# A two-layer diffusion backbone: plain fp32 products in place of three fp32r products each, one ring of 16 weight slots, and modulation vectors computed near their use

## The chip, the cores and the metric

The kernel runs on one core of one Trainium2 chip. The metric is the device time of one execution in microseconds (us). The kernel before took 2959.55 us in the median of three runs (2956.56 to 2964.95).

The profile calls the engines PE (TensorE's matmuls), PEld (its weight loads), DVE (VectorE), ACT (ScalarE), POOL (GpSimd) and SP (SyncE, which here only issues DMAs). A "product" below is one matmul of the algorithm: up to 128 rows of contraction, 128 or 80 tokens, up to 512 columns of weights.

## The reference, cut to what matters

Two layers work on 640 tokens (512 latent, 128 context) of width 1024. Every vector that shifts, scales or gates comes from a modulation: `mod = SiLU(cond) @ w_mod + b_mod`, for two conditions (`c` for latent tokens, `c_ctx` for context tokens), six vectors of 1024 per layer.

```python
def trunk_layer(x, mod, lp, lam_init, ctx):
    shift1, scale1, gate1, shift2, scale2, gate2 = jnp.split(mod, 6, axis=-1)
    h = rms_norm(x, lp["g_norm1"]) * (1 + scale1) + shift1
    mixed, ctx_t = token_mixing(h, lp, lam_init, ctx)
    x = x + gate1 * mixed
    h = rms_norm(x, lp["g_norm2"]) * (1 + scale2) + shift2
    x = x + gate2 * expert_choice_ffn(h, ...)
```

`token_mixing` projects `h` with one matrix of 2464 columns into four mixers (D latent attention, A differential, B neighbourhood, C windowed), runs their attention, projects each output to 1024 columns (`w_branch`), multiplies by sigmoid gates `h @ w_gate` (4096 columns), sums, and projects with `w_out`. `expert_choice_ffn` routes with a softmax over 16 experts; each expert takes its best 80 tokens (64 latent, 16 context) through gate, up and down matrices of 1024 x 1024 (a SwiGLU) and adds the weighted result back. All of it is fp32.

## The kernel before

**Weights.** All large weights come from HBM in chunks of 128 x 1024 fp32 (512 KB; narrower ones for the input projection), issued by SP into a ring of slots (`fill`, `matrix`). In the modulation and the dense part there are 8 slots, in the expert part 16. Their order is fixed by numbers (`chunk_no`, `plan_ring`).

**Products of three.** A large product is not one matmul. ACT writes the upper part of a weight chunk as fp32r (`split_high`, L1039), DVE subtracts it from the chunk to get the lower part (`split_low` L1346, in the expert loop `chunk_low` L1732). Activations are kept as an upper and a lower part too (`hT`, `oT`, `xeT`, `hidT`, `w_r2`; ACT at L1042, DVE at L1351). `three` then issues upper x upper (L465), upper activation x lower weight (L466), lower activation x upper weight (L467) into one bank. PE waits on `low_dve` before it touches a chunk. The small products of the attention (scores L813, values L841, query projection L742, keys L792) take plain fp32 operands, and so do the two matmuls of `mod_tail` (L656).

**Stages, in order.** (1) Modulation: all 12 vectors, 96 chunks of `w_mod`, before anything else of PE; `mod_rows` multiplies, `mod_evac` and `mod_tail` fold the parts and the bias, POOL stores the rows in DRAM (`mod_store`), later they are read back broadcast over the partitions (`mod_in`). (2) Per layer: norm and transposes (`norm_turn`, L624) woven with the D tiles, projections Aq and Akv, then attention units with dense tiles placed between scores, transposes and values by a plan (`plan_steps`, `between`), then `w_out` and the second norm. (3) The router's logits (L922 turns them back), a softmax, a top-k on DVE (it ends before L943), the gather of the first experts' rows (L953). (4) The expert loop: per expert 24 chunks, up, next gate, down, each 16 products. (5) Between the layers POOL waits for the last scatter, reloads `x` and broadcasts the modulation rows. (6) Final norm.

Of the kernel before, what the change touches and what calls it, by code (L numbers as in the profile page):

```python
# [31 lines left out]
KC = 2  # L32
NQ = KD // KC
RING = 8
HIGH = 4
RING_E = 16
HIGH_E = 8
SLOT_E = [8, 9, 10, 11, 12, 0, 1, 2, 3, 4, 5, 6, 7, 13, 14, 15]
N_MOD = 6 * D // NW
CH_MOD = NQ * N_MOD * L  # L40
# [6 lines left out]
N_CHUNKS = CH_MOD + L * CH_LAYER  # L47
# [116 lines left out]
def plan_uses():  # L164
# [6 lines left out]
    for x in order:  # L171
# [13 lines left out]
        by = "dve" if x[0] == "oT" or (x[0] == "dense" and x[1][0] == "B") else "act"  # L185
# [7 lines left out]
    seq = [x for step in AT for slot in step for x in slot if x[0] == "dense"] + [x for x in TAIL if x[0] == "dense"]  # L193
    lows, rest = {}, []
    for i, x in enumerate(seq):
        if x[2] == T - 1:
            c = CHUNK0[x[1]] + x[3] + HIGH
            if i + 2 < len(seq):
                lows.setdefault(seq[i + 2], []).append(c)
            else:  # L200
                rest.append(c)
    return use, at, before, freed, full, n, lows, rest


USE, USE_BANK, BEFORE, FREED, FULL, N_USE, LOWS_AFTER, LOWS_END = plan_uses()
# [7 lines left out]
def chunk_no(l, c):  # L213

    return CH_MOD + l * CH_LAYER + c


def width_of(g):

    c = (g - CH_MOD) % CH_LAYER  # L220
    if CH_MOD <= g < N_CHUNKS:
        for pc in STREAM:
            if pc[0] == "W" and CHUNK0[pc] <= c < CHUNK0[pc] + NQ:
                return W_IN[pc[1]][1]
    return NW


def plan_ring():


    slot, fills, free, hslot, hfree = [], [], [], [], []
    count, last, hlast = [0] * RING_E, [None] * RING_E, [None] * HIGH_E
    for g in range(N_CHUNKS):
        e = (g - CH_MOD) % CH_LAYER - CH_DENSE if g >= CH_MOD else -1
        a, h = (SLOT_E[e % RING_E], e % HIGH_E) if e >= 0 else (g % RING, g % HIGH)
        count[a] += 1
        slot.append(a)
        fills.append(count[a])
        free.append(None if last[a] is None else last[a] + 1)
        hslot.append(h)  # L240
        hfree.append(None if hlast[h] is None else hlast[h] + 1)
        last[a] = hlast[h] = g
    return slot, fills, free, hslot, hfree


SLOT, FILLS, SLOT_FREE, HSLOT, HIGH_FREE = plan_ring()
LOOP_FILLS = 2 * CH_EXP // RING_E


# [1819 lines left out]
```

## Time and profile before

| what | value |
|---|---|
| median of 3 runs | 2959.55 us (2956.56 to 2964.95) |
| the profiled execution's own time | 2957.3 us |
| its span in the profile | 2955.4 us |
| mean granted TensorE clock | 0.963 |
| busy: PE, PEld | 2677.4, 1913.4 us |
| busy: DVE, ACT, POOL | 1970.5, 1587.2, 469.1 us |
| moved by DMA | 593.75 MB, mean 201 GB/s |
| a 512 KB chunk, median from issue to landing | 3.8 us (`w_gate`) to 6.9 us (`w_e_up`), `w_mod` 6.4 us |

A matmul's row in the profile shows a duration that runs to its modelled end, while the next one has already started. What a matmul costs in a dense stream is therefore the distance between the starts of two neighbours, not its duration. "x4 1.46" in a timeline row is four instructions in a row that span 1.46 us together, the last one's full duration included. A row by stage gives the stretch, its length, then for PE, PEld, DVE, ACT and POOL the busy time (and the number of instructions), then the granted TensorE clock, the mean busy share of the DMA engines and GB/s. Some matmul records are missing from a trace, a few in a hundred.

### The profile page before, as it was taken

Reading aid. Unit: us, or ns where it says so; the run is one execution under the profiler, and the core shown is the slowest. Engines: PE = TensorE matmul, PEld = TensorE weight load, DVE = VectorE, ACT = ScalarE, POOL = GpSimd, SP = SyncE. Lnnn points to the kernel's source line nnn. Section 1 sums busy time; section 2 is a strip of 40 time slices with the busy share of each in tenths; the row PEclk is TensorE's granted clock in tenths of the full one; section 3 lists DMA queues with packets and bytes.
Section 4 is the critical chain, followed back from the end, with each engine's and each line's share of the span. In section 5 each row is a group of like instructions: output and inputs, shape, how many; then the busy total and the mean of one; then the engine's idle time right before and its main releaser. Section 6 shows DMA issues by size and latency. Waiting matters only on the chain.

```text
span 2955.4 us, 40730 instructions
## 1 busy us (share of the span) xinstructions
PE 2677.4 (91%) x13616; PEld 1913.4 (65%) x13616; DVE 1970.5 (67%) x3045; ACT 1587.2 (54%) x2302; POOL 469.1 (16%) x363
## 2 busy tenths in 40 slices
PE   7889999999995899999979999998999499999994
PEld 1267777777774566666648777787777366666662
DVE  7873366444436799999966346643434699999994
ACT  6743444333323677777753444433422287777773
POOL 1103000221210122121211100031122112211211
PEclk9989999999997899999999999999999699999997
DMA  9932111121333799999982211121124399999994
GB/s 360 380 123 57 39 40 43 43 67 41 119 136 121 278 384 377 380 374 388 376 291 78 74 33 37 36 79 36 59 101 163 109 369 379 385 372 377 386 379 167
DMA packets 191304, 593.75 MB, mean 201 GB/s; under 512 B 23752, under 2 KB 33798, under 8 KB 191174
## 3 DMA queue, kind: packets, MB, share of 16 engines
q1 hardware_dynamic: 171638, 527.66, 48.2%
q0 software_dynamic: 19536, 64.38, 7.4%
q8 instruction: 79, 1.29, 0.2%
q14 instruction: 51, 0.42, 0.0%
HBM read 566.73 MB, written 25.23 MB: 200 GB/s over the span
## 4 chain that ended last, share of the span: by engine, by line
PE 78%; DVE 8%; issue 5%; ACT 5%; DMA 3%; SPq 0%; POOL 0%; ACTq 0%; DVEq 0%; POOLq 0%
PE bank L465 21%; PE bank L467 20%; PE bank L466 20%; PE bank L841 4%; PE bank L813 4%; PE bank L831 2%; DVE low L1346 2%; DMA ring<-in_w_mod 2%; ACT high L1039 2%; PE bank L953 1%; DVE st L1591 1%; PE bank L990 1%; DVE sigr L1521 1%; DVE att L1426 1%; PE bank L624 1%
## 5 line engine op out<-in xcount | busy, mean ns | idle before, releaser
L1039 ACT ACTIVATE high<-ring 128x1024 fp32r<-128x1024 f32 (+1 forms) x1008 | 1056.3, 1052 | 416.1 <-PE bank L467 368.6
L1732 DVE TENSOR_TENSOR low<-ring,high 128x1024 fp32r<-128x1024 f32 x736 | 880.0, 1220 | 73.3 <-ACT high L1039 70.9
L465 PE MATMUL bank<-high,hT_high 128*128 128x512 f32 (+2 forms) x1280 | 521.1, 407 | 25.5 <-ACT sigr L1108 13.5
L466 PE MATMUL bank<-low,hT_high 128*128 128x512 f32 (+2 forms) x1280 | 486.0, 380 | 0.0
L467 PE MATMUL bank<-high,hT_low 128*128 128x512 f32 (+2 forms) x1280 | 484.1, 378 | 0.0
L465 PE MATMUL bank<-high,xeT_high 128*80 128x512 f32 x1056 | 419.0, 397 | 5.6 <-issue 3.5
L467 PE MATMUL bank<-high,xeT_low 128*80 128x512 f32 x1056 | 416.6, 394 | 0.0
L466 PE MATMUL bank<-low,xeT_high 128*80 128x512 f32 x1056 | 416.4, 394 | 0.0
L1346 DVE TENSOR_TENSOR low<-ring,high 128x1024 fp32r<-128x1024 f32 (+2 forms) x272 | 322.4, 1208 | 132.2 <-ACT high L1039 131.3
L1209 ACT ACTIVATE att<-bank,st 128x640 f32<-128x640 f32 (+3 forms) x200 | 136.5, 683 | 348.6 <-DVE st L1596 254.0
L465 PEld LDWEIGHTS bank<-high,hT_high 128*128 128x128 f32 x1280 | 243.4, 190 | 79.1 <-ACT sigr L1108 18.1
L467 PEld LDWEIGHTS bank<-high,hT_low 128*128 128x128 f32 x1280 | 242.8, 190 | 47.7
L466 PEld LDWEIGHTS bank<-low,hT_high 128*128 128x128 f32 x1280 | 244.0, 191 | 32.3
L465 PEld LDWEIGHTS bank<-high,xeT_high 128*80 128x80 f32 x1056 | 156.7, 148 | 90.3 <-issue 5.1
L467 PEld LDWEIGHTS bank<-high,xeT_low 128*80 128x80 f32 x1056 | 156.6, 148 | 87.5 <-issue 1.1
L1591 DVE TENSOR_REDUCE st<-bank 128x1 f32<-128x640 f32 (+3 forms) x200 | 136.5, 683 | 114.0 <-PE bank L813 111.8
L466 PEld LDWEIGHTS bank<-low,xeT_high 128*80 128x80 f32 x1056 | 157.1, 149 | 82.9 <-issue 0.7
L465 PE MATMUL bank<-high,hidT_high 128*80 128x512 f32 x480 | 190.1, 396 | 8.9 <-DVE hidT_low L1351 8.9
L1991 POOL DMA_INDIRECT x_resid<-oTr,idx_s x32 | 81.1, 2535 | 682.7 <-DVE oTr L1707 625.4
L466 PE MATMUL bank<-low,hidT_high 128*80 128x512 f32 x480 | 189.0, 394 | 0.0
L467 PE MATMUL bank<-high,hidT_low 128*80 128x512 f32 x480 | 188.7, 393 | 0.0
L1982 POOL DMA_INDIRECT U<-x_normed,idx_g x32 | 135.6, 4236 | 329.6 <-issue 97.4
(240 smaller groups left out, 3280.2 us busy)
## 6 DMA issues: line engine op xcount, KB each, us to landing
ring<-in_w_e_gate SPq DMA_DIRECT2D x256, 512.0 KB, 6.0
ring<-in_w_e_up SPq DMA_DIRECT2D x256, 512.0 KB, 6.9
ring<-in_w_e_down SPq DMA_DIRECT2D x256, 512.0 KB, 6.2
ring<-in_w_mod SPq DMA_DIRECT2D x96, 512.0 KB, 6.4
ring<-in_w_gate SPq DMA_DIRECT2D x64, 512.0 KB, 3.8
ring<-in_w_in SPq DMA_DIRECT2D x24, 512.0 KB, 4.4
ring<-in_w_branch SPq DMA_DIRECT2D x16, 512.0 KB, 4.1
ring<-in_w_out SPq DMA_DIRECT2D x16, 512.0 KB, 4.6
```

Of the source, the lines that this page charges most:

```text
L465: nc.tensor.matmul(out, lhs[0], rhs_high, start=start, stop=False)
L466: nc.tensor.matmul(out, lhs[0], rhs_low, start=False, stop=False)
L467: return nc.tensor.matmul(out, lhs[1], rhs_high, start=False, stop=stop)
L813: ins = mm(ps[p % 2][:, col:col + w], qT[r0:r0 + rn, b, un["m"] * P:(un["m"] + 1) * P], kT[r0:r0 + rn, b, a:a + w], start=True, stop=True)
L841: ins = mm(bank(6, P, P + HD), probT[:, ui % 2, i * P:(i + 1) * P], v_src(un, kb), start=(i == 0), stop=(i == len(un["kb"]) - 1))
L1039: A(high[:, HSLOT[g], :, 0:w], ring[:, SLOT[g], :, 0:w], ACT.Copy).then_inc(high_done, 1)
L1209: A(prob[:, p % 4, 0:w], ps[p % 2][:, 0:w], ACT.Exp, bias=negm[:, p % 8:p % 8 + 1], scale=SCALE[un["br"]], accum_out=sm[:, p % 8:p % 8 + 1 ...
L1346: V.tensor_tensor(low[:, SLOT[g], :, 0:w], ring[:, SLOT[g], :, 0:w], high[:, HSLOT[g], :, 0:w].bitcast(F32), ALU.subtract).then_inc(low_dv ...
L1591: then(V.tensor_reduce(mx[:, c8:c8 + 1], S[:, 0:w], AX.X, ALU.max))
L1732: V.tensor_tensor(low[:, SLOT[ahead], :, :], ring[:, SLOT[ahead], :, :], high[:, HSLOT[ahead], :, :].bitcast(F32), ALU.subtract).then_inc( ...
L1982: pool.indirect_dma_start(out=xe[0:CAP, b, :], out_offset=None, in_=xn_dram, in_offset=bass.IndirectOffsetOnAxis(ap=idx_g[:, b, 0:1], axis ...
L1991: pool.indirect_dma_start(out=x_dram, out_offset=bass.IndirectOffsetOnAxis(ap=idx_s[:, e, 0:1], axis=0), in_=ybuf[0:CAP, e, :], in_offset= ...
```

## The change

1. `three` is gone. Each product is one call of `matmul` with plain fp32 operands, read straight from the ring and from one copy of the activations. The upper and lower parts, their buffers and the instructions that made them (L1039, L1346, L1732, L1351 and their like) are gone; ACT alone copies transposed activations out of PSUM.
2. The ring has 16 slots throughout, and PE waits on the DMA's own semaphore (`ring_in`).
3. The 12 modulation vectors have buffers of their own (free parts of `U`, `M`, `sigr`) and are computed in four places: five at the front (three before the first norm, two woven with the first D tiles), four in layer 0 between the logits and the experts, two around the turn to layer 1 (one before its norm, one woven), one between logits and experts of layer 1. The bias comes in as a matmul of one row (`ones`), which starts each vector.

```diff
-RING = 8
-RING_E = 16
+RING = 16
+VECTORS = [(0, 1), (0, 0), (0, 2), (0, 4), (0, 3),
+           (1, 1), (1, 0), (0, 5), (1, 2),
+           (1, 4), (1, 3), (1, 5)]
+MOD_PLACE = {"front": range(0, 5), ("gap", 0): range(5, 9), "turn": range(9, 11), ("gap", 1): range(11, 12)}
...
-        def three(out, lhs, rhs_high, rhs_low, start, stop):
-            nc.tensor.matmul(out, lhs[0], rhs_high, start=start, stop=False)
-            nc.tensor.matmul(out, lhs[0], rhs_low, start=False, stop=False)
-            return nc.tensor.matmul(out, lhs[1], rhs_high, start=False, stop=stop)
...
 # SP, layer 0: where the chunks of w_mod are issued
+            for n in (0, 1):
+                mod_fills(n)
...
+                        if l == 0 and i == "D":
+                            mod_fills(MOD_NO[0, 2])
+                            small_loads()
+                            mod_fills(MOD_NO[0, 4])
+                        if l == 0 and i == "Aq":
+                            mod_fills(MOD_NO[0, 3])
...
+                sp.wait_ge(x_new, T * (l + 1))
+                for j in range(2):
+                    mod_fill(MOD_PLACE["gap", l][0] * KD + j)
+                sp.wait_ge(xn_ready, T * (2 * l + 2))
+                for j in range(2, KD * len(MOD_PLACE["gap", l])):
+                    mod_fill(MOD_PLACE["gap", l][0] * KD + j)
...
 # PE
+            def mod_chunk(c):
+                n, k = divmod(c, KD)
+                if k == 0:
+                    ...
+                    for h in range(2):
+                        mm(bank(MOD_BANKS[n][h])[0:2, :], ones[r:r + 1, :], b_row[n % 2][:, h * NW:(h + 1) * NW], start=True, stop=False)
+                pe.wait_ge(mod_full[MOD_SLOT[c]], 16 * MOD_FILLS[c])
+                for h in range(2):
+                    ins = mm(bank(MOD_BANKS[n][h])[0:2, :], csf[:, k, :], mod_slot[MOD_SLOT[c]][:, h * NW:(h + 1) * NW],
+                             start=False, stop=(k == KD - 1))
+                ins.then_inc(mod_used, 1)
...
-                        ins = three(bank_use(r, 0, w), [t[:, kk, m * P:(m + 1) * P] for t in left],
-                                    high[:, HSLOT[g], k, 0:w], low[:, SLOT[g], k, 0:w], kk == 0, kk == n - 1)
+                        ins = mm(bank_use(r, 0, w), left[:, kk, m * P:(m + 1) * P], ring[:, SLOT[g], k, 0:w],
+                                 start=(kk == 0), stop=(kk == n - 1))
...
+                n0 = MOD_PLACE["gap", l][0]
+                mod_chunks(n0, 0, 6)
                 pe.wait_ge(aff_ready, l + 1)
...
+                mod_chunks(n0, 6, KD)
+                for n in MOD_PLACE["gap", l][1:3]:
+                    mod_chunks(n, 0, KD)
                 pe.wait_ge(top_ready, l + 1)
...
+                for n in MOD_PLACE["gap", l][3:]:
+                    mod_chunks(n, 0, KD)
                 pe.wait_ge(topT_ready, l + 1)
+                pe.wait_ge(mod_ev, MOD_PLACE["gap", l][-1] + 1)
...
-                        split_done(g + k, i)
+                        ring_in(g + k, i)
                         for half in range(2):
-                            ins = three(bank(first + half)[0:CAP, :], stat(k), high[:, HSLOT[g + k], half, :],
-                                        low[:, SLOT[g + k], half, :], k == 0, k == KD - 1)
+                            ins = mm(bank(first + half)[0:CAP, :], stat(k), ring[:, SLOT[g + k], half, :], start=(k == 0), stop=(k == KD - 1))
...
 # ACT: one vector leaves PSUM; the buffer modsum is free when the one before is stored
+            def mod_evac(n):
+                act.wait_ge(mod_used, KD * (n + 1))
+                if n:
+                    act.wait_ge(mod_out, 16 * n)
```

How PE's order moves at the front. Before, PE begins with the modulation; these rows are the end of its first vector (`high` and `low` are the two parts of a weight chunk, `csT` the conditions in parts, `pair_sum` the matmul that folds parts and bias).

```order
61 L644 MATMUL bank<-high,csT 4x512
62 L643 MATMUL bank<-low,csT 2x512
63 L644 MATMUL bank<-high,csT 4x512
64 L656 MATMUL bank<-U,pair_sum 2x512 x2
65 L644 MATMUL bank<-high,csT 4x512
```

That goes on for 12 vectors. Now PE begins like this (`ones` is the bias row's matmul, `U,csf` a chunk's two products, L643 the transposes of the normed tokens, `ring,hT` a D tile).

```order
1 L662 MATMUL bank<-mod_box,ones 2x512 x2
2 L665 MATMUL bank<-U,csf 2x512 x16
3 L662 MATMUL bank<-mod_box,ones 2x512 x2
4 L665 MATMUL bank<-U,csf 2x512 x16
5 L662 MATMUL bank<-mod_box,ones 2x512 x2
6 L665 MATMUL bank<-U,csf 2x512 x16
7 L643 MATMUL bank<-ident,att 128x128 x16
8 L662 MATMUL bank<-mod_box,ones 2x512 x2
9 L665 MATMUL bank<-U,csf 2x512 x8
10 L723 MATMUL bank<-ring,hT 128x416 x8
```

Three vectors stand ahead of the first transposes, and four chunks ahead of each of the first four D tiles. A D tile was 24 matmuls of three kinds and is 8.

Between router and experts of layer 0, PE before (L922 turns the logits, L940 the softmax, L943 and L944 the top-k's result, L953 the gathered rows of expert 0):

```order
3122 L922 MATMUL bank<-ident,sigr 128x16 x2
3123 L940 MATMUL bank<-ident,lg 16x128 x5
3124 L943 MATMUL bank<-ident,sigr 80x16
3125 L944 MATMUL bank<-ident,sigr 80x16
3126 L953 MATMUL bank<-ident,U 128x80 x8
```

and now (the same five are L942, L961, L967, L968 and L977):

```order
670 L942 MATMUL bank<-ident,sigr 128x16 x2
671 L662 MATMUL bank<-mod_box,ones 2x512 x2
...
675 L961 MATMUL bank<-ident,lg 16x128 x5
...
687 L665 MATMUL bank<-M,csf 2x512 x4
688 L967 MATMUL bank<-ident,sigr 80x16
689 L968 MATMUL bank<-ident,sigr 80x16
...
694 L665 MATMUL bank<-U,csf 2x512 x4
695 L977 MATMUL bank<-ident,U 128x80 x8
```

Six chunks stand between logits and softmax, 18 between softmax and top-k, 8 behind the top-k: 32 chunks in three places where PE had nothing.

## Rows read from the trace of the kernel before

**Rows 1.** Busy time by stage: engines, granted clock, DMA share, GB/s.

```profile
0.00:172.70 172.70, 131.85 (x432) 32.53 (x432) 134.14 (x133) 120.05 (x135) 19.18 (x41) 0.90 0.94 350
258.00:845.00 587.00, 553.27 (x3126) 443.00 (x3125) 273.60 (x658) 225.04 (x467) 75.93 (x63) 0.99 0.18 57
933.40:974.60 41.20, 3.45 (x17) 2.27 (x18) 31.33 (x69) 9.92 (x12) 5.33 (x2) 0.54 0.06 16
974.60:1534.80 560.20, 554.02 (x2552) 356.91 (x2550) 514.05 (x550) 435.73 (x475) 103.59 (x29) 1.00 1.00 370
```

**Rows 2.** Start of the run: engine, line, operation (columns: start us, us).

```profile
6.55 0.31 ACT L1047 ACTIVATE csf<-cT 128x8 f32<-128x8 f32 x2 [4.51 <-DMA mask_sw<-in_k_mask_sw]
11.47 0.58 PE L644 MATMUL bank<-high,csT 128*4 128x512 f32 x1 [11.47 <-DVE low L1346]
```

**Rows 3.** Expert loop, PE in time: 16 matmuls in a row.

```profile
1199.97 0.39 PE L466 MATMUL bank<-low,xeT_high 128*80 128x512 f32 x1
...
1203.43 0.39 PE L466 MATMUL bank<-low,xeT_high 128*80 128x512 f32 x1
```

**Rows 4.** Dense part, PE in time: 23 matmuls in a row.

```profile
875.16 0.40 PE L465 MATMUL bank<-high,hT_high 128*128 128x512 f32 x1
...
880.30 0.40 PE L466 MATMUL bank<-low,hT_high 128*128 128x512 f32 x1
```

**Rows 5.** Plain fp32 matmuls: in time, and durations min/median/max with counts.

```profile
224.00 1.46 PE L742 MATMUL bank<-M 128*128 128x384 f32 x4
158.49 1.87 PE L656 MATMUL bank<-U,pair_sum 5*2 5x512 f32 x4
L742 PE MATMUL bank<-M x40: 484/486/488, 224.0 to 1635.8; 128*128 128x384 f32 x40
L656 PE MATMUL bank<-U,pair_sum x48: 586/587/1056, 39.0 to 167.6; 5*2 5x512 f32 x48
```

**Rows 6.** Counts of products by shape (the first matmul of each three).

```profile
L465 PE MATMUL bank<-high,hT_high 128*128 128x512 f32 x1040 | 443.3, 426 | 25.4 <-ACT sigr L1108 13.5 <-DVE low L1346 6.2 <-ACT U L1100 4.8
L465 PE MATMUL bank<-high,xeT_high 128*80 128x512 f32 x1056 | 419.0, 397 | 5.6 <-issue 3.5 <-DVE xeT_low L1351 2.1
L465 PE MATMUL bank<-high,hidT_high 128*80 128x512 f32 x480 | 190.1, 396 | 8.9 <-DVE hidT_low L1351 8.9
L465 PE MATMUL bank<-high,oT_high 128*128 128x512 f32 x160 | 68.7, 429 | 7.0 <-DVE sigr L1521 5.8 <-ACT sigr L1108 1.2
L465 PE MATMUL bank<-high,hT_high 128*128 128x256 f32 x160 | 47.8, 298 | 0.2
L465 PE MATMUL bank<-high,hT_high 128*128 128x416 f32 x80 | 30.0, 375 | 0.0
```

**Rows 7.** PE between router and experts of layer 0, and at the turn.

```profile
940.49 1.24 PE L940 MATMUL bank<-ident,lg 128*16 128x128 f32 x5 [6.88 <-DVE lg L1676]
962.46 0.24 PE L943 MATMUL bank<-ident,sigr 16*80 16x16 f32 x1 [20.73 <-DVE sigr L1689]
971.86 1.30 PE L953 MATMUL bank<-ident,U 80*128 80x80 f32 x8 [9.09 <-DMA U<-x_normed,idx_g]
1553.95 1.94 PE L624 MATMUL bank<-ident,att 128*128 128x128 f32 x8 [19.04 <-DVE att L1428]
```

**Rows 8.** Who PE waited for in the whole run: us in total, times, longest.

```profile
PE bank L465 <- ACT sigr L1108: 14.7, 16, 1.4
PE bank L841 <- issue: 14.0, 20, 1.6
PE bank L813 <- ACT att L1177: 9.8, 16, 1.3
PE bank L624 <- DVE hT_low L1351: 9.5, 4, 4.4
PE bank L465 <- DVE hidT_low L1351: 8.9, 28, 0.3
PE bank L465 <- DVE low L1346: 6.2, 2, 3.3
```

More of the change, by code:

```diff
@@ L184, in plan_uses @@
             open_at = None
-        by = "dve" if x[0] == "oT" or (x[0] == "dense" and x[1][0] == "B") else "act"
+        by = "dve" if x[0] == "dense" and x[1][0] == "B" else "act"
         n[by] += 1
@@ L192, in plan_uses @@
             full[r] = ("full", n["full"])
[L193 to L205, printed above, removed]
+    return use, at, before, freed, full, n
+USE, USE_BANK, BEFORE, FREED, FULL, N_USE = plan_uses()
 def count_of(*key):
@@ L228, in plan_ring @@
 def plan_ring():
[L231 to L242, printed above, removed]
@@ L243, in plan_ring @@
-    return slot, fills, free, hslot, hfree
-SLOT, FILLS, SLOT_FREE, HSLOT, HIGH_FREE = plan_ring()
-LOOP_FILLS = 2 * CH_EXP // RING_E
+    slot = [g % RING for g in range(N_CHUNKS)]
+    fills = [g // RING + 1 for g in range(N_CHUNKS)]
+    free = [None if g < RING else g - RING + 1 for g in range(N_CHUNKS)]
+    return slot, fills, free
+SLOT, FILLS, SLOT_FREE = plan_ring()
+LOOP_FILLS = 2 * CH_EXP // RING
+VECTORS = [(0, 1), (0, 0), (0, 2), (0, 4), (0, 3),
+           (1, 1), (1, 0), (0, 5), (1, 2),
+           (1, 4), (1, 3), (1, 5)]
@@ new lines, with plan_mods @@
+MOD_NO = {v: n for n, v in enumerate(VECTORS)}
+MOD_BANKS = [(4, 6), (0, 1), (4, 6), (4, 6), (4, 6), (0, 5), (4, 7), (0, 5), (4, 7), (2, 3), (4, 6), (0, 5)]
+GAINS = [n for n, (_, s) in enumerate(VECTORS) if s in (1, 4)]
+MOD_PLACE = {"front": range(0, 5), ("gap", 0): range(5, 9), "turn": range(9, 11), ("gap", 1): range(11, 12)}
+MOD_SLOTS = ["U0", "U1", "U2", "U3", "U4", "U5", "U6", "S0", "M0", "M1", "M2"]
+def plan_mods():
+    slot, fills, free = [], [], []
+    count, last = {}, {}
+    order = {"front": ["U0", "U1", "U2", "U3", "U4", "U5", "U6"], "turn": ["U0", "U1", "U2", "U3", "U4", "U5", "U6"]}
+    for place, vectors in MOD_PLACE.items():
+        last = {}
+        names = order.get(place, ["U5", "U6", "M0", "M1", "M2"])
+        for i in range(KD * len(vectors)):
+            if place == "turn":
+                name = "S0" if i == 2 else names[(i - (i > 2)) % len(names)]
+            else:
+                name = names[i % len(names)]
+            count[name] = count.get(name, 0) + 1
+            slot.append(name)
+            fills.append(count[name])
+            free.append(None if name not in last else last[name] + 1)
+            last[name] = len(slot) - 1
+    return slot, fills, free
@@ L666, in _, with mod_chunks @@
+            def mod_chunks(n, a, b):
+                for k in range(a, b):
+                    mod_chunk(n * KD + k)
+            for n in range(3):
+                mod_chunks(n, 0, KD)
+            pe.wait_ge(mod_ev, 2)
             for l in range(L):
@@ L1557, in between @@
                                 gate_mul(pc[1], m)
-                            for c in LOWS_AFTER.get(("dense", pc, m, kq), []):
-                                split_low(chunk_no(l, c))
-                        elif what == "oT":
-                            turn_o_low(*x)
                         elif what == "on":
```

580 lines of the change are left out of this document (209 added, 371 removed).

## The prediction

> **What bounds the kernel now.** I read four things in this order. First the busy time by stage [rows 1]. In the expert loop of layer 0 (974.6 to 1534.8) PE is busy for 554.02 of 560.20 us, at the full clock, and the DMA engines' share is 1.00 with 370 GB/s: two resources are full at once. In the attention part (258 to 845) PE is busy for 553.27 of 587.00 us and the DMA share is 0.18: only PE is full. In the first 172.7 us the DMA share is 0.94, and between router and experts (933.4 to 974.6) PE works for 3.45 of 41.20 us. So PE sets the time nearly everywhere, save in the modulation stage and at three short chains.
>
> Second, what a product costs PE. In the loop 16 matmuls in a row start between 1199.97 and 1203.43 [rows 3]: 3.46/15 = 0.2307 us each, 0.692 for the three that make a product. In the dense part 23 start between 875.16 and 880.30 [rows 4]: 5.14/22 = 0.2336, 0.701 for three. Third, what a plain fp32 matmul costs, since the kernel has some [rows 5]. The code calls L742 twice per token tile, 5 tiles, 2 layers: 20 calls, and the trace has 40 matmuls. So each plain call becomes two instructions. Four of them span 1.46 us with 0.486 for the last: (1.46 - 0.486)/3 = 0.325 us for 384 columns. L656, with 512 columns, gives (1.87 - 0.587)/3 = 0.428. Fourth, the list of PE's waits [rows 8], to see what else could give way.
>
> **The change, part by part.**
>
> *Products.* By L656 a plain product of 512 columns costs 2 x 0.428 = 0.856 us; by L742, scaled with its columns, 2 x 0.325 x 512/384 = 0.867. L742 has full 128 x 128 weights like the dense part, L656 has 2 columns of weights but the right width. I take 0.857, near L656, since the difference is in rounding of the starts, and keep 0.867 as the far end. The counts [rows 6]: 1056 + 480 = 1536 expert products of 512 columns, and in the dense part 1040 + 160 of 512, 160 of 256 and 80 of 416, which is 1200 + 80 + 65 = 1345 in units of 512. Experts: 1536 x (0.857 - 0.692) = 253 us. Dense: 1345 x (0.857 - 0.701) = 210. The router's 80 small products are 128 columns wide and add about 3 (by the same ratio). Together +466 us. Nothing hides it: it is PE's own time where PE is busy for 94 to 99% [rows 1].
>
> In the expert loop, what bounded beside PE stops to bound. Its rate before is 560.2/16 = 35.0 us an expert, after 35.0 + 48 x 0.165 = 42.9, and the same bytes then need only 35.0/42.9 = 0.82 of the DMA engines. So no second limit adds to it.
>
> *The conversions on ACT and DVE* (upper and lower parts) go. They were beside PE's work, so their time counts only where PE waited for it: 9.5 us for L1351 at the transposes, 8.9 for `hidT_low`, 6.2 for L1346 [rows 8], 24.6 us together, gone but for the ACT copy that stays. The other three rows there (ACT L1108, the values L841, ACT L1177, together 38.5 us) are waits for engines that get lighter while PE's filler between the attention's steps gets longer; I take half, 19. That is -44 us; the ends are 0 and -63.
>
> *Modulation, front.* Before, the first transposes of tokens start at 172.7 (the end of the first stage in [rows 1]). After, three vectors stand before them. A vector is 8 chunks of two products and one pair for the bias, 9 x 2 x 0.856 = 15.4 us. The conditions are ready at 6.55 + 0.31 [rows 2], so PE can start at 7; PE's first matmuls ran slow (0.58 us instead of the 0.40 of [rows 3]), and the stage had a granted clock of 0.90 [rows 1], so I add 2: 7 + 46.2 + 2 = 55. Two other things could end later. Supply: a chunk is 0.524 MB, at the stage's 350 GB/s 1.50 us, under the 1.71 that PE needs, so the first 16 chunks and the five loads of x (2.6 MB, 7.5 us) are there by 4 + 24 + 7.5 = 36, when PE is at its 15th. The chain of the norm: the second vector ends at 55 - 15.4 = 39.6, then copy, store, broadcast back and two DVE passes, which is the turn's chain of 19.04 us [rows 7] without its scatter and with no reload of x; I take three quarters, 14: 54. So I take 57 for the first transposes, 116 us earlier than before.
>
> *Modulation, woven.* Two vectors in layer 0 and one in layer 1 stand between D tiles, where PE had no hole to speak of: 3 x 15.4 = +46.
>
> *Modulation between router and experts, layer 0.* PE had 41.2 us here with three waits: 6.88 for the softmax, 20.73 for the top-k, 9.09 for the gathered rows [rows 7]. Now 6 chunks and a bias pair (7 x 1.71 = 12.0) stand in the first, 18 chunks and two bias pairs (34.2) in the second, 8 chunks and one (15.4) in the third. Each is longer than its wait, so the sum of the three counts: 61.6, plus about 3.7 for the transposes around them and 1.5 for the last copy out of PSUM, which PE now waits for. 66.8 - 41.2 = +26. This is also the place where a wait is added with something behind it: PE's `mod_ev` wait stands before the transposes of expert 0's rows, and behind it the whole expert loop. ACT copies a vector out only after the one before is stored, and that store stands behind the two gathers on POOL; these are issued when the top-k is through, 15 us earlier, so I cost it at nothing more.
>
> *Layer 1.* One vector: 12.0 instead of 6.88 in the first wait, the rest under the top-k: +5. *The turn.* 15.4 us of vector lie in a wait of 19.04 [rows 7]; five of its chunks are only asked for when the last expert is done, at 1.50 us each and some 4 us for the first: about 12 + 4 us, still under it. I take +1 for the shared transfers. The end of the program stays.
>
> **The sum**, against the span: 2955.4 + 466 - 44 - 116 + 46 + 26 + 5 + 1 = 3339. The profiled execution's own time is 1.9 us above its span, and the median of the runs 2.3 above that: 3343 us, 13% slower.
>
> **The rivals.**
>
> *The four passes cost as much as fp32r passes.* Each stream of 512 columns in a large product takes 0.2307 or 0.2336 us here, not 0.214 (half of L656's 0.428). If the reason lies in the operands (128-partition weights and a ring slot as the moving side), a plain product pays it too: 4 x 0.2307 - 0.692 = 0.231 in the loop, 0.234 in the dense part, so 1536 x 0.231 + 1345 x 0.234 = 670 instead of 463 us. Time 3343 + 207 = 3550. For it: no plain matmul with both 512 columns and full weights is in the trace. Against: L742 has full weights and runs at 0.325 for 384 columns, which is L656's rate to 1.5%. Chance 0.06.
> The Trainium skill, "FP8 and Floating Point Precision" (TensorE Precision Notes), counts a true fp32 product as four passes of the array, all pairings of upper and lower part. Against the three passes here that would be a ratio of 4/3 for the same pass; the trace's two double-length instructions agree with the four, and its 0.857/0.692 = 1.24 says that the passes are shorter than those of today.
>
> *Late modulation chunks.* In the gap five slots feed PE. If a chunk took 12 us from its free slot to landing because the ring's refill shares the queue, a chunk would come every 2.4 us instead of 1.71: 32 x 0.7 = 22 us; the same in the D tiles of layer 0 (16 chunks, 11 us) and a late front or turn (15 and 10 us) give 58: 3401. For it: in the first stage the DMA engines were 0.94 busy. Against: in the gap they stood at 0.06 [rows 1]. Chance 0.14.
>
> *The other side: a plain large product is one instruction of 0.428 us.* If the pair that L742 shows were a matter of its shape or of how it was built, a product would be 0.428 in place of 0.692 or 0.701. The experts would then stay at the DMA's 35.0 us each, the dense part would gain 1345 x 0.273 = 367, and the time be 2959.6 - 367 - 44 - 116 + 46 + 32 = 2511. The change pays from the point where a product costs less than 0.69 + (44 + 116 - 46 - 32)/2881 = 0.72 us. Against it: the 40 instructions for 20 calls, and the same doubling in L656 (12 vectors, two halves, 48 instructions). Chance 0.02.
>
> **How the numbers follow.** The forecast has 0.78, the rivals 0.06, 0.14 and 0.02. Its own range: the waits give +44 or -19, the price of a product up to +29 (2881 x 0.010), the front and gap 15 either way. The range is 3285 to 3420; it takes in the late chunks and leaves out the other two and the corners of the first. What a measurement of this kernel can tell from no change is about 0.3%, 9 us. All cases but one are far above: slower 0.97, within 0.3% 0.01, faster 0.02.
>
> **What the profile after would show.** Matmuls at L995 and L723 twice as many as products, with starts 0.428 us apart; 0.46 would speak for the first rival. First L643 near 57 us. An expert in 43 us at a DMA share near 0.8. 67 us between the logits of layer 0 and the first expert, 46 in layer 1. Waits for L1351 and L1346 gone, the ACT and DVE busy time halved or less. The prediction is wrong if the starts are 0.46 or more apart, if PE's waits for `mod_box` or the chunks of `w_mod` exceed 30 us, or if the loop is still tied to the DMA.

## The result: 3331 us, 12.5% slower, and the profile after

The changed kernel takes 3331.25 us (median of four runs, 3330.73 to 3333.09), beside 2959.62 us of the kernel before on the same chip. The ratio is 1.1255, with a 95% interval of 1.1235 to 1.1274. The forecast was 3343 us, in a range of 3285 to 3420. The likeliest case came; some of its terms were off in both directions, and the sections below show which.

The page's head. PE's busy time rose by 518 us; that of DVE fell from 1970.5 to 679.0, and that of ACT from 1587.2 to 561.0 us.

```profile
span 3329.3 us, 30010 instructions
PE 3195.4 (96%) x10560; PEld 1451.3 (44%) x10560; DVE 679.0 (20%) x1797; ACT 561.0 (17%) x1291; POOL 309.3 (9%) x359
```

The stages of the kernel after, layer 0 and the first part of layer 1 (columns as in [rows 1]): front, projections woven with vectors (the "D stage"), attention, `w_out` with the second norm and logits, router to experts, experts, turn, D stage of layer 1; then router to experts of layer 1.

```profile
0.00:61.50 61.50, 53.17 (x108) 9.12 (x108) 2.90 (x6) 6.33 (x11) 12.44 (x19) 0.94 0.92 334
61.50:203.60 142.10, 135.29 (x417) 65.50 (x416) 32.93 (x91) 31.18 (x76) 31.45 (x46) 0.96 0.43 145
203.60:850.20 646.60, 626.73 (x2597) 352.22 (x2598) 204.79 (x593) 174.18 (x410) 58.12 (x61) 1.00 0.16 51
850.20:939.30 89.10, 88.29 (x326) 46.75 (x324) 27.79 (x36) 19.61 (x42) 10.31 (x17) 1.00 0.46 163
939.30:1007.10 67.80, 66.02 (x161) 12.79 (x161) 21.42 (x60) 6.53 (x13) 10.80 (x11) 0.97 0.69 228
1007.10:1683.70 676.60, 676.60 (x1784) 247.21 (x1784) 44.36 (x107) 42.16 (x95) 34.36 (x29) 1.00 0.91 307
1683.70:1710.80 27.10, 15.75 (x38) 2.93 (x37) 4.08 (x5) 5.12 (x9) 6.75 (x11) 0.84 0.97 365
1710.80:1834.10 123.30, 119.90 (x380) 63.27 (x380) 33.74 (x91) 27.94 (x69) 30.66 (x45) 0.95 0.32 107
...
2569.40:2612.90 43.50, 19.95 (x53) 4.81 (x53) 21.27 (x59) 3.57 (x7) 2.50 (x3) 0.73 0.20 60
```

Three stages of the kernel before that [rows 1] does not have: D stage, `w_out` with norm and logits, turn.

```profile
172.70:261.70 89.00, 85.87 (x463) 74.75 (x463) 48.89 (x112) 35.40 (x79) 23.93 (x40) 0.97 0.20 65
845.20:933.40 88.20, 77.65 (x446) 64.19 (x444) 45.99 (x62) 25.55 (x48) 13.17 (x20) 0.94 0.53 190
...
1534.80:1554.00 19.20, 0.17 (x2) 0.08 (x2) 4.08 (x5) 4.17 (x7) 6.25 (x10) 0.57 0.62 185
```

Side by side, in us. "Forecast" is the prediction's price of a product (0.857 in place of 0.692 or 0.701) times the stage's products, plus its terms for the vectors. A dense product here counts by its columns: 92.5 units of 512 in the D stage, 500 in the attention, 80 in `w_out`.

| stage | before | after | change | forecast, without waits |
|---|---|---|---|---|
| front | 172.7 | 61.5 | -111.2 | -116 |
| D stage, layer 0 | 89.0 | 142.1 | +53.1 | 14.4 + 30.8 = +45 |
| attention, layer 0 / 1 | 583.5 / 582.7 | 646.6 / 646.7 | +63.1 / +64.0 | +78 each |
| `w_out`, norm, logits | 88.2 / 89.6 | 89.1 / 88.6 | +0.9 / -1.0 | +14 each |
| router to experts | 41.2 / 41.0 | 67.8 / 43.5 | +26.6 / +2.5 | +26 / +5 |
| experts | 560.2 / 561 | 676.6 / 678.5 | +116.4 / +117.5 | +127 each |
| turn | 19.2 | 27.1 | +7.9 | +1 |
| D stage, layer 1 | 89.6 | 123.3 | +33.7 | 14.4 + 15.4 = +30 |

The price of a product, to be set beside [rows 3 to 5]: 27 matmuls in a row in the expert loop, 30 in the dense part of the kernel after.

```profile
1199.71 11.75 PE L995 MATMUL bank<-ring,U 128*80 128x512 f32 x27
...
1211.86 0.59 PE L995 MATMUL bank<-ring,U 128*80 128x512 f32 x1
```

```profile
879.43 13.04 PE L925 MATMUL bank<-ring,hT 128*128 128x512 f32 x30
```

(11.75 - 0.59)/26 = 0.429 us, and (13.04 - 0.60)/29 = 0.429: a plain product of 512 columns costs 0.858 us whatever its weights are (80 or 128 columns), and the counts by shape, which answer to [rows 6], have two instructions for each:

```profile
L995 PE MATMUL bank<-ring,U 128*80 128x512 f32 x3072 | 1331.1, 593 | 1.1 <-ACT U L1056 1.1
L723 PE MATMUL bank<-ring,hT 128*128 128x512 f32 x1760 | 818.8, 600 | 13.7 <-ACT sigr L1116 9.8 <-ACT U L1108 2.8 <-ACT oTr L1194 0.8
```

The 3072 are 2 x (1056 + 480). What PE waited for in the kernel after, to be set beside [rows 8]:

```profile
PE bank L643 <- DVE att L1375: 17.5, 5, 11.4
PE bank L967 <- DVE sigr L1585: 17.2, 1, 17.2
PE bank L723 <- ACT sigr L1116: 10.9, 16, 1.1
PE bank L861 <- issue: 8.9, 20, 0.5
PE bank L833 <- ACT att L1187: 7.6, 16, 0.5
PE bank L662 <- DMA mod_box<-in_b_mod: 7.3, 2, 5.7
```

The waits for lower parts are gone. Those of the attention are still there, as often as before (16, 20, 16 times) and shorter: 14.7, 14.0, 9.8 us became 10.9, 8.9, 7.6. The 17.2 us are the top-k of layer 1, where [rows 7] had 20.73 in layer 0; in layer 0 it is now covered. New is the wait for the bias row, 7.3 us in two waits: the longer, 5.7 us, lies ahead of PE's first matmul, which came at 11.47 in the kernel before; the other is 1.6 us, in the front. 11.4 of the first row's 17.5 us are the turn.

### The profile page after: what moved, and what is told of

Same layout as the page of the kernel before. It is cut to its first block, busy times and chain, and to the rows that moved or that the text cites. A ratio compares the mean times of both kernels' runs of the same rounds, so it can differ in the third digit from the quotient of the medians.

```text
span 3329.3 us, 30010 instructions
## 1 busy us (share of the span) xinstructions
PE 3195.4 (96%) x10560; PEld 1451.3 (44%) x10560; DVE 679.0 (20%) x1797; ACT 561.0 (17%) x1291; POOL 309.3 (9%) x359
## 4 chain that ended last, share of the span: by engine, by line
PE 93%; DVE 2%; DMA 2%; ACT 1%; issue 1%; SPq 0%; POOL 0%; DVEq 0%; POOLq 0%; ACTq 0%
PE bank L995 40%; PE bank L723 31%; PE bank L665 4%; PE bank L925 4%; PE bank L861 4%; PE bank L833 4%; PE bank L851 2%; PE bank L643 1%; PE bank L662 1%; PE bank L977 1%; PE bank L1016 1%; DMA att<-x_resid 1%; DMA x_resid<-oTr,idx_s 0%; PE bank L948 0%; PE bank L758 0%
## 5 line engine op out<-in xcount | busy, mean ns | idle before, releaser
L995 PE MATMUL bank<-ring,U 128*80 128x512 f32 x3072 | 1331.1, 593 | 1.1 <-ACT U L1056 1.1
L723 PE MATMUL bank<-ring,hT 128*128 128x512 f32 (+2 forms) x2240 | 952.2, 563 | 13.7 <-ACT sigr L1116 9.8
L995 PEld LDWEIGHTS bank<-ring,U 128*80 128x80 f32 x3072 | 456.2, 150 | 825.0 <-issue 823.5
L723 PEld LDWEIGHTS bank<-ring,hT 128*128 128x128 f32 x2240 | 398.9, 190 | 349.5 <-issue 312.5
L1056 ACT ACTIVATE U<-bank 128x320 f32<-128x320 f32 x128 | 49.1, 435 | 1035.7 <-PE bank L1016 551.8
L723 PE MATMUL bank<-ring,oTr 128*128 128x512 f32 x320 | 148.2, 599 | 1.2 <-ACT sigr L1116 1.2
L833 PE MATMUL bank<-att 32*128 32x128 f32 (+6 forms) x976 | 134.5, 356 | 11.1 <-ACT att L1187 7.6
L665 PE MATMUL bank<-U,csf 128*2 128x512 f32 x292 | 141.0, 636 | 1.0 <-DMA U<-in_w_mod 1.0
L925 PE MATMUL bank<-ring,hT 128*128 128x512 f32 x320 | 138.3, 592 | 0.0
L861 PE MATMUL bank<-U,att 128*128 128x64 f32 x720 | 98.8, 273 | 1.0 <-issue 1.0
L851 PE MATMUL bank<-ident,att 128*128 128x128 f32 x624 | 94.4, 273 | 0.0
```

What stands on the lines that cost most here:

```text
L665: ins = mm(bank(MOD_BANKS[n][h])[0:2, :], csf[:, k, :], mod_slot[MOD_SLOT[c]][:, h * NW:(h + 1) * NW], start=False, stop=(k == KD - 1))
L723: ins = mm(bank_use(r, 0, w), left[:, kk, m * P:(m + 1) * P], ring[:, SLOT[g], k, 0:w], start=(kk == 0), stop=(kk == n - 1))
L833: ins = mm(ps[p % 2][:, col:col + w], qT[r0:r0 + rn, b, un["m"] * P:(un["m"] + 1) * P], kT[r0:r0 + rn, b, a:a + w], start=True, stop=True)
L851: ins = tr(dst, prob[:, un["passes"][0] % 4, i * P:(i + 1) * P], ident[:, :])
L861: ins = mm(bank(6, P, P + HD), probT[:, ui % 2, i * P:(i + 1) * P], v_src(un, kb), start=(i == 0), stop=(i == len(un["kb"]) - 1))
L925: ins = mm(bank(4 + r % 4), mergedT[:, kk, m * P:(m + 1) * P], ring[:, SLOT[g], k, :], start=(kk == 0), stop=(kk == KD - 1))
```

## The experiments

All ran beside executions of the kernel before on the same chip. Where a time stands without a ratio it is one execution.

### Products alone, and places alone

Two kernels complete a square. The first is the kernel after with all 12 vectors at the front:

```diff
-MOD_PLACE = {"front": range(0, 5), ("gap", 0): range(5, 9), "turn": range(9, 11), ("gap", 1): range(11, 12)}
+MOD_PLACE = {"front": range(0, 12)}
...
-            for n in range(3):
+            for n in range(12):
                 mod_chunks(n, 0, KD)
```

> The kernel after with all 12 modulation vectors computed at the front again, in plain fp32 (the placement undone, the products kept plain). Theory (placing the vectors mostly moves PE's work, since PE is full nearly everywhere): the first transposes come at 12 x 15.4 + 7 to 10 = 195 us instead of 61.5 (+134), and the woven vectors (46), the longer gap of layer 0 (27), of layer 1 (3) and the longer turn (8) go: +50, so 3381 us. Rival (in the gaps and between the D tiles the vectors cost nothing, the whole 111 us of the front are gained): +111 to +134, 3442 to 3465 us. Second rival (the front is bound by transfers, 96 chunks at 1.50 us, 150 us in all): 3331 + (155 - 61.5) - 84 = 3340.

The second is the kernel before, its products of three kept, with the vectors in their new places (their own products in plain fp32):

```diff
-CH_MOD = NQ * N_MOD * L
+CH_MOD = 0
...
+MOD_PLACE = {"front": range(0, 5), ("gap", 0): range(5, 9), "turn": range(9, 11), ("gap", 1): range(11, 12)}
```

> The kernel before, products still of three fp32r matmuls with upper and lower parts, and only the modulation changed: by place, plain fp32 matmuls, as in the kernel after. Theory (the two halves of the change add up, the products cost +466 less the waits and the placement is worth what it is worth in the kernel after): first transposes near 61 us (-111), woven vectors +46, gap of layer 0 +27, of layer 1 +3, turn +8: -27, so about 2932 us. Rival (with DVE and ACT busy with the parts, the modulation in the gap delays the top-k and the first experts' parts): the gap of layer 0 grows by 40 and more, and the time is 2945 to 2975.

| | vectors at the front | vectors by place |
|---|---|---|
| three fp32r products | 1 (before) | 0.9957 (0.9941 to 0.9974), 2949.8 us |
| one plain fp32 product | 1.1364 (1.1345 to 1.1383), 3366.6 us | 1.1255 (1.1235 to 1.1274), 3331.3 us |

Each number is the ratio to the kernel before. So the products alone cost 13.6%, and the places gain 0.4% with three products and, as 1.1255/1.1364 = 0.990, 1.0% with plain ones. The loss is the products', as forecast; the places are the useful half of the change. (The lower row has the ring of 16 slots too, and no run parts it from the products; but PE waited for no chunk of the ring in either kernel, or in the one with the vectors at the front.)

Neither experiment came where its theory had it. The first, at 3366.6 us, lies 14 us under its theory (3381) and 27 above its second rival (3340); the rival of 3442 and more is out. The second was to come at 2932 us and took 2949.8. That is in the range of its rival, but not by the rival's way: the gap of layer 0 grew by 30.7 us, not by 40 and more. What the theory had too small is the woven vectors, 39.7 + 20.8 = 60 us on the two D stages and not 46, and the gap of layer 1, 6.5 us and not 3. So the two halves of the change do not simply add up.

By stage, the plain products with the vectors at the front (front; attention; router to experts, experts):

```profile
0.00:214.10 214.10, 198.90 (x432) 35.40 (x433) 2.99 (x8) 18.40 (x34) 34.10 (x37) 0.96 0.82 280
...
319.00:965.70 646.70, 626.84 (x2598) 352.32 (x2599) 204.75 (x593) 174.19 (x410) 58.04 (x60) 1.00 0.16 51
...
1054.70:1086.60 31.90, 2.55 (x17) 1.79 (x17) 21.28 (x59) 2.42 (x5) 3.02 (x4) 0.58 0.12 29
1086.60:1762.00 675.40, 675.40 (x1777) 246.93 (x1778) 44.52 (x108) 42.16 (x95) 34.31 (x29) 1.00 0.92 309
```

And three products with the vectors by place (front; attention; router to experts, experts, turn):

```profile
0.00:63.80 63.80, 54.13 (x109) 9.31 (x109) 6.83 (x10) 9.59 (x15) 12.44 (x19) 0.95 0.90 327
...
192.50:774.80 582.30, 549.98 (x3117) 441.10 (x3118) 273.35 (x656) 222.56 (x461) 73.04 (x59) 1.00 0.18 56
...
862.80:934.70 71.90, 68.11 (x160) 12.82 (x161) 31.25 (x69) 14.06 (x20) 13.85 (x10) 0.95 0.74 246
934.70:1493.80 559.10, 552.93 (x2552) 356.40 (x2552) 514.14 (x550) 435.76 (x475) 89.48 (x29) 1.00 1.00 370
1493.80:1519.90 26.10, 15.76 (x38) 2.95 (x38) 4.07 (x5) 3.99 (x7) 6.79 (x11) 0.88 0.97 363
```

The attention and the experts follow the kind of product alone (646.7 with plain, 582.3 with three), wherever the vectors are. (The last view of the first block stops at 1762.0; the last product of that loop ends at 1765.2, so that the stage has 678.6 us.) The longer turn (26.1) follows the places alone: with plain products and the vectors at the front it took 19.5 us, from 1765.2 to 1784.7. The gap between router and experts was 41.2 us, is 31.9 with plain products and nothing in it, and 71.9 with three and four vectors in it: without upper and lower parts the chain itself is some 9 us shorter. The front is worth more with plain products (214.1 to 61.5) than with three (172.7 to 63.8), which is why the places gain more there; the 214.1 is from an execution 8 us above that kernel's median, so that the two can't be compared to the last microsecond.

### Is the expert loop still tied to the DMA engines?

```diff
-                            ins = mm(bank(first + half)[0:CAP, :], stat(k), ring[:, SLOT[g + k], half, :], start=(k == 0), stop=(k == KD - 1))
+                            w = NW // 2 if 0 < k < KD - 1 else NW
+                            ins = mm(bank(first + half)[0:CAP, 0:w], stat(k), ring[:, SLOT[g + k], half, 0:w], start=(k == 0), stop=(k == KD - 1))
```

Six of eight expert products work on half their columns; the bytes are the same.

> The kernel after, with each expert product but the first and last of a matrix done on 256 of its 512 columns (the other columns of the experts' results are left out). PE then needs 3 x 2 x (2 x 0.858 + 6 x 0.432) = 25.8 us an expert plus transposes, and every weight is still loaded. Theory (under PE's 42.3 us lies a second limit, the transfer of the weights, at the 35.0 us an expert of the kernel before): the loop runs at 33 to 36 us an expert, 3331 - 32 x 7.8 = 3080 us. Rival (the transfers have slack, the 35.0 of before were PE's alone): 27 us an expert, near 2850 us.

It took 3021.9 us. The expert loop of layer 0, and PE's longest waits in the whole run:

```profile
1005.20:1527.00 521.80, 469.68 (x1784) 237.87 (x1784) 44.37 (x107) 42.17 (x95) 34.35 (x29) 0.99 1.02 391
```

```profile
PE bank L996 <- DMA ring<-in_w_e_up: 47.0, 58, 1.8
PE bank L996 <- DMA ring<-in_w_e_gate: 34.5, 83, 1.5
PE bank L996 <- DMA ring<-in_w_e_down: 20.0, 84, 1.6
```

521.8/16 = 32.6 us an expert, with PE waiting for weights (50 us in this loop). That is the floor that the transfers set with this ring and this order of issues, and neither kernel stood on it: 35.0 us before, 42.3 after. The kernel after is bound by PE alone there, by a margin of 9.7 us an expert. The theory had the kind of limit right and its size wrong: I had put the floor at 33 to 36, at the rate of the kernel before, and the whole came out shorter than its 3080. So the 35.0 us of the kernel before were PE's, and the share of 1.00 there did not mean that the transfers were full.

### Where PE's waits in the attention went

The attention grew by 63 us a layer where its products alone make 78. Is it that ACT and DVE are lighter, or that PE's products between the steps last longer? The kernel after gets unused work on both engines back:

```diff
+                            if x[1] == T - 1:
+                                for _ in range(4):
+                                    act.wait_ge(extra_act, n_extra["act"])
+                                    A(extra[:, 0, :], rope_flat[:, 0:180], ACT.Copy).then_inc(extra_act, 1)
+                                    n_extra["act"] += 1
```

(and the like on DVE, with a subtraction).

> The kernel after, with unused work added in the attention stage: at each dense weight chunk four ACT copies and four DVE subtractions of 180 columns, about what the upper and lower parts of the kernel before cost there (ACT was busy 222 us in that stage before and 174 after, DVE 273 and 205). The results are not touched. Theory (the attention stage lost 15 us of PE waits a layer because ACT and DVE are lighter): the stage goes from 646.6 to 655-662 us, and the whole to 3348-3362. Rival (the waits went because PE's plain products between two steps of the attention last longer, 0.857 in place of 0.701 us each, so that the other engines have more time): the stage stays within 5 us of 646.6 and the whole within 10 us of 3331. If both busy times rise as meant and PE does not notice, the rival has it.

It took 3363.2 us. The attention of layer 0, and the waits of the whole run that had been 8.9, 7.6 and 2.7 us (10.9 stayed 10.9):

```profile
204.40:868.70 664.30, 634.46 (x2597) 354.84 (x2598) 279.43 (x797) 241.10 (x618) 58.95 (x61) 0.99 0.16 50
```

```profile
PE bank L864 <- issue: 12.9, 22, 1.7
PE bank L836 <- ACT att L1190: 9.9, 16, 1.1
PE bank L878 <- ACT oTr L1197: 6.1, 3, 2.8
```

The stage went from 646.6 to 664.3 us (in layer 1 from 646.7 to 661.2): 17.7 and 14.5 us, the size of the missing 15 and 14. The theory holds, with a reserve: ACT was loaded to 241 us, more than the 222 of the kernel before (DVE 279, before 273), and the stage and the whole came out 2 and 1 us above the forecast ranges. Nor are the 17.7 us all waits. PE's idle time in the stage went from 19.9 to 29.8 us (32.0 in the kernel before); the other 7.7 us are in its busy time, where the granted clock, 1.00 all through in the kernel after, fell to 0.50 (1.2 GHz) in three stretches. So ACT and DVE load can cost as much as what vanished; that all of the 15 us came from there is likely, not shown.

### What bounds the gap with four vectors in it

The products of the four vectors between router and experts work on 64 of 512 columns (`w = 64 if n in MOD_PLACE["gap", 0] else NW`).

> The kernel after, with the products of the four vectors in the gap of layer 0 on 64 columns instead of 512 (the rest of these vectors is left out); chunks are loaded, bias matmuls, copies and stores stay. PE's work there falls from 61.7 to 6.9 + 32 x 0.22 = 14 us. Theory (the gap's 67.8 us are PE's matmuls in a row): it falls back to the waits of before plus what does not fit them, 41 to 48 us, -20 to -27, 3305 to 3311 us. Rival (the supply of chunks through five slots, or the chain of copies and stores, holds it up): the gap stays above 58 us and the time within 10 of 3331.

It took 3316.2 us. The gap, and PE's waits in it:

```profile
941.30:990.40 49.10, 31.77 (x161) 14.30 (x161) 21.42 (x60) 6.72 (x13) 10.81 (x11) 0.52 0.86 315
```

```profile
PE bank L666 <- DMA M<-in_w_mod: 9.2, 9, 3.2
PE bank L666 <- DMA U<-in_w_mod: 6.4, 6, 2.4
```

The gap fell from 67.8 to 49.1 us, just above the theory's 41 to 48. So PE's products bounded it, and the chunks of `w_mod` come next: PE waited 15.6 us for them, where in the kernel after it waited for none. 32 chunks between 941.5 and 987 are 1.4 us each, and the last stands 13 us behind the top-k's result (973.5). Part of the 49.1 us is the clock: it stood at 0.50 from 943 to 995, so that three of the four vectors' bias matmuls took 3.5 us and not 1.8, and the expert loop began at half speed. The whole gained 15 us, short of the 20 to 27 expected; it was run once.

### The turn between the layers

It took 27.1 us in place of 19.2, forecast 20.2. POOL in the kernel before, then after: the last scatter is issued, and when it has landed the first tile of `x` is asked for.

```profile
1537.37 1.39 POOL L1991 DMA_INDIRECT x_resid<-oTr,idx_s  x1 [8.76 <-DVE oTr L1707]
1543.15 0.62 POOL L1858 DMA_DIRECT2D att<-x_resid  x1 [4.38 <-DMA x_resid<-oTr,idx_s]
```

```profile
1686.04 1.39 POOL L1841 DMA_INDIRECT x_resid<-oTr,idx_s  x1 [12.06 <-DVE oTr L1597]
1696.02 0.62 POOL L1701 DMA_DIRECT2D att<-x_resid  x1 [8.60 <-DMA x_resid<-oTr,idx_s]
```

5.8 us became 10.0, at a DMA share of 0.97. Two holds on SP test whether the vectors' chunks are the reason. The first keeps back the eight chunks of the woven vector, the second the five of the vector ahead of it as well:

```diff
                             for k in range(3, 2 * KD):
+                                if k == 3:                      # second hold
+                                    sp.wait_ge(y_out, 16 * NE * l)
+                                if k == KD:                     # first hold
+                                    sp.wait_ge(x_in[T - 1], 16 * (2 * l + 1))
                                 mod_fill(MOD_NO[1, 4] * KD + k)
```

The first hold alone:

> The kernel after, where SP holds back the eight chunks of the woven vector at the turn between the layers until the last tile of x has been reloaded (4.2 of the 11.4 MB that are moved there). Theory (the turn took 27 us in place of 19 because the scatter, the reload of x and the w_mod chunks share DMA engines that are 0.97 busy): the turn falls to 19-22 us; the woven vector then waits 0-3 us for its first chunk; the whole 3323-3328. Rival (the turn is long because PE itself has 15.4 us of products and a chain behind them): the turn stays at 26-28 us, and the held chunks come late, 3331-3340.

Both holds (what this text calls "the second hold alone" is the row "first hold" of the table below):

> The kernel after, with both holds at the turn: the last five chunks of the vector ahead of layer 1 wait on SP until the last scatter has landed, and the eight of the woven vector until x is reloaded. With the second hold alone the turn was 23.4 us, and the scatter still took 9.7 us to the reload (5.8 in the kernel before). Theory (the scatter is slow because w_mod chunks share its DMA engines): scatter to reload falls to 5.5-7 us; the chunks then come beside the reload; the turn is 19-22 us, and the turn with the D stage behind it 144-147 us (150.4 in the kernel after, 147.8 with the one hold). Rival (the scatter is slow for itself, now that POOL issues it later or behind other work): it stays at 9-10 us, and the held chunks make the turn 26-30 us.

POOL with both holds:

```profile
1687.02 1.39 POOL L1845 DMA_INDIRECT x_resid<-oTr,idx_s  x1 [12.07 <-DVE oTr L1601]
1692.92 0.62 POOL L1705 DMA_DIRECT2D att<-x_resid  x1 [4.51 <-DMA x_resid<-oTr,idx_s]
```

| | scatter to reload | turn | turn + D stage | whole |
|---|---|---|---|---|
| after | 10.0 | 27.1 | 150.4 | 3331.3 |
| first hold | 9.7 | 23.4 | 147.8 | 3330.8, ratio 1.1256 (1.1237 to 1.1274) |
| both holds | 5.9 | 25.5 | 151.4 | 3332.9, one execution |

The contention is shown: between scatter and reload 3.47 MB moved in the kernel after, and 0.33 MB, the scatter's own, in the kernel before and with both holds, and with nothing beside it the scatter is back at 5.9 us. That is as its theory had it. With the first hold the turn, 23.4 us, lay between its theory (19 to 22) and its rival (26 to 28). Neither order brings the turn to 19 to 22 us, or gains anything that can be measured. What is held back comes later, and PE then waits for it (6.0 us for `w_mod` with both holds). In the stretch of the turn the kernel after moves 9.90 MB at 365 GB/s, the kernel before 3.54 MB at 185. The turn was a chain of latencies with room on the DMA engines (share 0.62), and is now one in which they are busy for 0.97 of it. The bytes alone do not set its length: with the holds 6.3 and 6.6 MB moved in it (shares 0.84 and 0.76), and it still took 23.4 and 25.5 us, in part for the chunks that came late.

The three-product version with the vectors by place got the same holds, as the version that could beat both kernels:

> The version with three fp32r products for each large product and the modulation vectors by place (2949.8 us), with the same hold of the woven vector's chunks at the turn. Its turn is 26.1 us. If the DMA engines bound the turn, it falls to 19-22 us and the whole to 2942-2946, about 0.6% under the kernel before; if not, 2949-2955.

> The version with three fp32r products and the vectors by place (2949.8 us; turn 26.1, with the one hold 23.3), with both holds. By the same theory the turn is 19-22 us and the whole 2943-2949; by the rival 2951-2957.

They took 2950.1 us (ratio 0.9965, 0.9951 to 0.9979) and 2948.5 us (0.9968, 0.9958 to 0.9978), against 0.9957 (0.9941 to 0.9974) without a hold; their turns are 23.3 and 25.3 us. All three are 0.3 to 0.4% faster than the kernel before, and can't be told from each other: the holds give nothing here either.

## Why the prediction was right, step by step

- *The price of a product* (0.857 us): right, 0.858 measured, for both widths of weights. The whole loss stands on it. The rival of four passes at the pace of an fp32r pass is out: the starts are 0.429 us apart, not 0.46. So is the other side, of one instruction a product: 3072 matmuls for 1536 products.
The Trainium skill, "FP8 and Floating Point Precision" (TensorE Precision Notes), gives true fp32 four passes; the trace agrees in that a product takes two instructions, each nearly twice as long as an fp32r one (0.429 against 0.231 to 0.234 us). Three fp32r passes took 0.692 to 0.701 us, so that the price is 1.22 to 1.24 times as high and not 4/3; why an fp32r pass is the longer one, no run here shows.
- *The conversions* (-44 us, ends 0 and -63): the mechanism right, the term too small. Over the stages that hold only products, the change is short of the forecast by 15 and 14 us (attention), 13 and 15 (`w_out`, norm, logits), 11 and 9 (experts), 77 us in all. I had taken the waits from the head of the list of the whole run, 24.6 us for lower parts. The list of `w_out`'s stage alone, below, has 10.2 us of them a layer, of which the 2.5 us were not in my rows; that of the experts has 7.2 where I counted 4.5. Half of the attention's waits, 19 us for both layers, turned out as 24. The lists of waits of the three stages are shorter after by 12, 10 and 7 us a layer, 58 us together. The other 19 lie in PE's own busy time, which grew by less than the products' price: 75.2 and 76.5 us (attention, 78 forecast), 10.6 and 9.3 (`w_out`, 14), 122.6 and 124.1 (experts, 127). Some 14 of them are a term that the sum does not have, the clock. In the kernel before the granted clock fell from 1.00 to 0.50 (1.2 GHz) behind PE's waits in `w_out`'s stage: from 885.4 to 888.6, after a wait of 2.9 us, and from 922.9 to 929.7, in and behind the wait of 4.4; the same twice in layer 1, and once in the attention of each layer (373.4 to 380.2, 1755.8 to 1759.2), where the waits ahead are of 1.3 us and less. The 14 us are half of PE's busy time in these stretches, an estimate: at 0.50 the fp32r matmuls start 0.43 us apart in place of 0.23. In the kernel after it is 1.00 all through these two stages. That the waits brought it down is read from the order of the rows; no run tests it.

```profile
PE bank L624 <- DVE hT_low L1351: 4.8, 2, 4.4
PE bank L465 <- DVE low L1346: 2.9, 1, 2.9
PE bank L624 <- DVE hT_low L1628: 2.5, 2, 2.0
```

(the kernel before, 845.2 to 933.4; in the kernel after the same stretch has 0.8 us of waits.) The second of these waits, and matmuls some 4 us on:

```profile
883.85 0.47 PE L465 MATMUL bank<-high,hT_high 128*128 128x512 f32 x1 [2.92 <-DVE low L1346]
...
887.39 0.63 PE L467 MATMUL bank<-high,hT_low 128*128 128x512 f32 x1
887.82 0.63 PE L465 MATMUL bank<-high,hT_high 128*128 128x512 f32 x1
```

- *The front* (-116): -111. The first transposes came at 61.5, not 57. PE began at 5.7 and not at 7, and waited 1.6 us for the second row of `b_mod` and 1.0 for a chunk. The rest is slow matmuls, for which I had added 2 us: the first vector took 19.0 us and the third 18.5, the waits taken off, where one at full clock makes 15.4. In the third the granted clock stood at 0.50 from 43.3 to 50.1; in the first the starts lie 0.88 us apart at the outset, as at half speed, though the clock's row reads 1.00 there. The norm's chain was mis-sized too, 20 us behind the end of the second vector (40.4) and not 14. It ended with PE, DVE's last pass at 59.10 + 1.22 = 60.3, so that it would have allowed only some 1 us less:

```profile
5.71 3.57 PE L662 MATMUL bank<-mod_box,ones 1*2 1x512 f32 x4 [5.71 <-DMA mod_box<-in_b_mod]
...
24.70 1.87 PE L662 MATMUL bank<-mod_box,ones 1*2 1x512 f32 x4
...
59.10 1.22 DVE L1375 TENSOR_TENSOR att<-att,oTr 128x1024 f32<-128x1024 f32 x1
```

- *The woven vectors* (+46): the two D stages cost 12 us more than products and vectors make (53.1 + 33.7, against 45.2 + 29.8). 3.7 us of it is idle time of PE in layer 0 (6.8 us, before 3.1), where it waits 4.3 us for the second tile's norm until 66.94. Some 4.6 us are the clock, which stands at 0.50 at the start of the stages, for 9 and 12 us where it was 6 and 8 in the kernel before. The other 4 I did not follow.
- *Router to experts*: +26.6 for +26 in layer 0, +2.5 for +5 in layer 1. With plain products the empty gap is 31.9 us and not 41.2 (the square above), but in layer 0 the vectors are longer than either, so only their own length counted. In layer 1 the vector costs 11.5 us against that gap, and the lighter chain, for which the forecast had no term, gives back 9: that +5 is so near is in part luck. In layer 1 the wait of 17.2 us for the top-k is left open, and PE works for 19.95 of the 43.50 us.
- *The turn* (+1): wrong, +7.9. The step said that the chunks' 12 + 4 us lie under the chain and added 1 us "for the shared transfers". It counted when the chunks arrive, and not what they do to the scatter and the reload beside them.
- *The rest of the late-chunks rival*: no. In the gap PE waited for no chunk.
- *The DMA share of the loop* (near 0.8): 0.91. The bytes behaved as forecast, 307 GB/s against 370, a ratio of 0.83. The busy share is not proportional to them. The prediction read the 1.00 of the kernel before as a full resource, and the experiment on half columns shows that it was not: 391 GB/s at 1.02.
The Trainium skill, "Perfetto Trace Analysis" (Identifying the Most-Contended Engine), warns that occupancy misleads for the 16 DMA engines and points to the bytes moved. This case agrees: shares of 0.91, 1.00 and 1.02 go with 307, 370 and 391 GB/s, and at the first PE waited 0.6 us in all.

Taken together: products 466, woven vectors 46, router to experts 29, front -111, turn 8, and waits -77 with 12 given back in the D stages: 373, measured 3329.3 - 2955.4 = 373.9 us. The span of 3339 was forecast and 3329 came, nearer than its terms deserve: the waits were 33 us too small, and the front, the woven vectors and the turn 24 us too small the other way. The lower end of the range, 3285, is also below what the terms named for it reach (3343 - 19 - 30 = 3294, with 15 us for the front and 15 for the gap).

## What to carry to other kernels

Before fewer instructions are taken for less work, read the distance between the starts of a plain fp32 matmul and of an fp32r one in the trace: here one plain product costs 1.22 to 1.24 times three reduced ones, and PE was the bound, so that 2300 us of ACT and DVE work that vanished bought back some 77 us. Price an edit stage by stage, with the list of waits of each stage and not that of the run, and look at the granted clock behind each wait, since a wait that goes can take a slow stretch with it. And where transfers are moved beside a chain of latencies, ask what they do to its DMAs, not only whether they arrive in time; where they fill the engines for the whole stretch, another order may only move the wait to another place, as both orders tried here did.

## What the runs showed of the hardware

- Transfers share the engines across queues: a scatter of 80 rows issued by POOL took 5.8 us to the next step alone, 9.0 to 10.0 in the four kernels with five or more chunks of 512 KB issued by SP beside it, and 5.8 and 5.9 in the two where these were held.
- The core's transfers reach more than the 370 GB/s of the kernel before: 391 over an expert loop of 522 us when PE asks faster. The share read 1.00 at 370 already.
- The granted clock fell to 0.50 (1.2 GHz) behind waits of PE: 1.5 us behind one of 2.9 us in `w_out`'s stage of the kernel before, and 1.3 us behind one of 1.6 us in the front of the kernel after. In the stretches read here it stood there for 3 to 12 us, and for 52 us in the kernel with narrow products in the gap. Matmuls of 512 columns start 0.43 us apart then, as fp32r in place of 0.23, and 0.86 as plain fp32 in place of 0.43.
- A plain fp32 matmul with 80 columns of weights is as long as one with 128 or 2: 0.429 us for 512 columns.
